# The sample tokens' stages shifted by half an iteration in a fused two-layer recurrent decoder step

**Profile.** The page is one execution under the profiler, slowest core; times in us unless marked ns, Lnnn a source line. Parts: engine busy times, 40 slices in busy tenths (PEclk is TensorE's granted clock), DMA queues, the critical chain, the costliest instruction groups (busy, mean ns, idle before and its releaser), DMA issues.

```text
span 953.7 us, 23913 instructions; the slowest of 8 cores (924.8 to 953.7 us)
## 1 busy us (share of the span) xinstructions
PE 772.9 (81%) x8238; PEld 523.5 (55%) x8238; DVE 604.9 (63%) x1157; ACT 485.8 (51%) x919; POOL 315.3 (33%) x404
## 2 busy tenths in 40 slices
PE   1530748999989988998979899999899889889584
PEld 1320535767565746565656558576657556575431
DVE  4899417663757394757647375848567685867554
ACT  3241517563735554554545365747547564656443
POOL 6867212222212344354212112122122554541220
PEclk9755868999989989989989989999889989999777
DMA  9992943253434526365469653041403365341202
GB/s 183 206 227 43 148 79 62 66 141 86 101 106 68 170 73 187 84 199 136 153 203 164 207 168 106 7 149 24 139 18 139 68 173 115 113 110 42 76 20 91
DMA packets 113286, 110.91 MB, mean 116 GB/s; under 512 B 78512, under 2 KB 87616, under 8 KB 112416
## 3 DMA queue, kind: packets, MB, share of 16 engines
q0 software_dynamic: 10128, 33.28, 18.5%
q10 hardware_dynamic: 16768, 54.83, 16.3%
q1 hardware_dynamic: 86272, 21.27, 10.4%
HBM read 96.57 MB, written 38.77 MB: 142 GB/s over the span
## 4 chain that ended last, share of the span: by engine, by line
PE 55%; DVE 14%; DMA 12%; issue 8%; ACT 4%; POOL 3%; SPq 2%; ACTq 1%; DVEq 1%; POOLq 0%
PE P_bank L372 40%; PE Q_bank L372 13%; DMA U<-scr_u 4%; DVE wout L762 3%; DMA scr_g<-g 2%; DMA y<-xo 2%; DMA xt<-xp 1%; SPq L1109 1%; DMA gF<-scr_g 1%; POOL rs L1694 1%; DVE attG L1394 1%; PE P_bank L415 1%; DVE xo L1511 1%; DVE mixT L762 1%; DVE mixT L1600 1%
## 5 line engine op out<-in xcount | busy, mean ns | idle before, releaser
L372 PE MATMUL P_bank<-hT,win 128*128 128x256 bf16 x2432 | 298.6, 280 | 17.5 <-ACT up L1178 7.1
L372 PEld LDWEIGHTS P_bank<-hT,win 128*128 128x128 bf16 x2432 | 236.9, 100 | 60.9 <-issue 21.1
L372 PE MATMUL P_bank<-wout,mixT 128*128 128x512 bf16 x512 | 129.2, 413 | 7.8 <-DVE mixT L1407 5.2
L372 PE MATMUL P_bank<-win,hT 128*128 128x512 bf16 (+1 forms) x512 | 108.3, 367 | 0.0
L372 PEld LDWEIGHTS P_bank<-wout,mixT 128*128 128x128 bf16 x512 | 51.7, 105 | 78.1 <-issue 32.2
L1694 POOL TENSOR_TENSOR rs<-rs,sz 128x512 f32<-128x512 f32 x48 | 57.8, 1207 | 89.2 <-ACT rs L1317 89.2
L372 PEld LDWEIGHTS P_bank<-win,hT 128*128 128x128 bf16 x512 | 52.7, 107 | 39.5 <-issue 17.3
L1600 DVE SCALAR_TENSOR_TENSOR mixT<-Q_bank,pp,rs 128x256 bf16<-128x256 f32 x96 | 41.5, 478 | 45.4 <-POOL rs L1694 45.4
L1638 POOL CAST SbH<-S 128x192 bf16<-128x192 f32 x48 | 17.9, 374 | 146.4 <-DVE S L1437 146.4
L1377 DVE TENSOR_TENSOR hT<-P_bank,pp 128x1024 bf16<-128x1024 bf16 x32 | 39.1, 1223 | 36.6 <-PE P_bank L415 36.2
L415 PE MATMUL P_bank<-kb_sb,xs 128*128 128x128 bf16 x256 | 21.4, 231 | 47.6 <-DVE kg L1527 25.8
(11 more groups left out here) (299 smaller groups left out, 1579.4 us busy)
## 6 DMA issues: line engine op xcount, KB each, us to landing
xo<-xp ACTq DMA_DIRECT2D x16, 512.0 KB, 6.2
y<-xo ACTq DMA_DIRECT2D x16, 512.0 KB, 6.5
xt<-y ACTq DMA_DIRECT2D x16, 512.0 KB, 5.4
xt<-xp ACTq DMA_DIRECT2D x14, 512.0 KB, 5.0
xo<-y ACTq DMA_DIRECT2D x14, 512.0 KB, 5.8
yp<-xo ACTq DMA_DIRECT2D x14, 512.0 KB, 2.8
win<-w_in POOLq DMA_DIRECT2D x9, 512.0 KB, 14.7
win<-wb_in ACTq DMA_DIRECT2D x9, 512.0 KB, 6.2
```

The lines of the kernel that those rows point to most:

```text
L372: return pe.matmul(out, lhsT=lhsT, rhs=rhs, start=start, stop=stop, skip_group_check=True)
```

**Timings so far.**

| | before |
|---|---|
| time, median of 3 runs | 961.09 us (957.73 to 975.01) |
| the profiled execution's own time | 954.72 us |
| its span, slowest of 8 cores | 953.7 us (cores 924.8 to 953.7) |
| TensorE busy | 772.9 us, 81% |
| VectorE busy | 604.9 us, 63% |
| ScalarE busy | 485.8 us, 51% |
| GpSimd busy | 315.3 us, 33% |
| chain of waits: TensorE, VectorE, DMA, issue | 55%, 14%, 12%, 8% of the span |
| chain of waits: ScalarE, GpSimd | 4%, 3% |
| granted TensorE clock, mean of each core | 0.878 to 0.898 |

**Reference program.**

```python
def mixer_layer(x, s_hg, s_gla, s_re, s_im, ...):
    h = rmsnorm(x, norm_g)
    p = jnp.einsum('btd,de->bte', h, w_in).astype(f32)
    qa, fa, ia, za, qb, kb, vb, zb, rb, uc, zc = jnp.split(p, _split_points(), axis=-1)
    ...
    o_a, s_hg_new = gated_recurrence(q_a, k_a, ia, log_f, s_hg)      # S = a S + k v^T ; o = S^T q
    o_a = head_rmsnorm(o_a, hg_norm_g) * silu(za)
    o_b, s_gla_new = gated_recurrence(qb * B_DK ** -0.5, kb, vb, log_g, s_gla)
    o_b = head_rmsnorm(o_b, gla_norm_g) * silu(zb)
    y_c, s_re_new, s_im_new = s5_ssm(uc, ..., s_re, s_im)
    y_c = gelu(y_c); o_c = y_c * sigmoid(y_c @ w_glu + b_glu) * silu(zc)
    return x + concat([o_a, o_b, o_c]) @ w_out, s_hg_new, s_gla_new, s_re_new, s_im_new
```

**Change tried.** The stages of the sample tokens move by half an iteration. The pieces j = 1 and 3 of the states, which were summed, cast, multiplied and stored at the end of iterations S5 and S6, are summed after `dve_attG` of the next iteration (S6, S7), and their store and the next load stand ahead of `pool_states`. The pieces j = 0, 2 and 4 keep their iteration, but are summed on VectorE after `dve_qk`, cast on ScalarE behind the exponentials, multiplied on TensorE behind `pe_v(b, 0)` into a bank of ring P (the odd pieces stay in Q), and multiplied on GpSimd behind `pool_states`; the load that follows them is issued between `pool_states0` and `pool_rz`. The S5 products move from the end of S3 to the middle of S4, and the transfers of the S5 result with the first load of a state from S4 to the begin of S5, behind `pool_zin` and `pool_zcs`. `pool_s_move` goes behind the same two. No arithmetic is added or taken away.

```diff
--- before.py
+++ after.py
@@ -314,6 +314,9 @@
             if ino:
                 P.plan("out00", o)
                 P.plan("out01", o)
+            for k in (6, 7):
+                if at(it, k) is not None:
+                    Q.plan("s_o", (at(it, k), 2 * (k - 6) + 1))
             if at(it, 2) is not None:
                 Q.plan("s_hT", at(it, 2))
             if at(it, 8) is not None:
@@ -321,17 +324,20 @@
             if ino:
                 P.plan("out10", o)
                 P.plan("out11", o)
+            if at(it, 4) is not None:
+                Q.plan("s_V", at(it, 4))
+                Q.plan("s_y", at(it, 4))
             if inb:
                 P.plan("qkA", b)
                 P.plan("qkB", b)
+            if ina:
+                for j in range(3):
+                    Q.plan("o%d" % j, a)
+            if inb:
+                P.plan("v0", b)
             for k in (5, 6, 7):
                 if at(it, k) is not None:
-                    Q.plan("s_o", (at(it, k), 2 * (k - 5)))
-            if ina:
-                for j in range(3):
-                    Q.plan("o%d" % j, a)
-            if inb:
-                P.plan("v0", b)
+                    P.plan("s_o", (at(it, k), 2 * (k - 5)))
             if ina:
                 Q.plan("sm0", a)
             if inx:
@@ -358,12 +364,6 @@
                 P.plan("s_in", at(it, 2))
                 P.plan("s_v0", at(it, 2))
                 P.plan("s_v1", at(it, 2))
-            if at(it, 3) is not None:
-                Q.plan("s_V", at(it, 3))
-                Q.plan("s_y", at(it, 3))
-            for k in (5, 6):
-                if at(it, k) is not None:
-                    Q.plan("s_o", (at(it, k), 2 * (k - 5) + 1))
             if at(it, 8) is not None:
                 P.plan("s_o0", at(it, 8))
                 P.plan("s_o1", at(it, 8))
@@ -682,8 +682,9 @@
 
         def pe_s_o(l, j):
             pe.wait_ge(sm["a_sbf"], 5 * l + j + 1)
-            pe.wait_ge(*Q.before("s_o", (l, j)))
-            ps = Q.bank("s_o", (l, j))
+            R = P if j % 2 == 0 else Q
+            pe.wait_ge(*R.before("s_o", (l, j)))
+            ps = R.bank("s_o", (l, j))
             sbv = SB[:, 0:512].bitcast(BF16).rearrange("p (b v) -> p b v", b=16)
             for b in range(16):
                 if j < 3:
@@ -697,7 +698,7 @@
                     for e in range(2):
                         r = slice(32 * e, 32 * e + 32)
                         ins = mm(ps[e * 64:(e + 1) * 64, b:b + 1], sbv[r, b, :], sbm[r, 64 + b:65 + b], True, True)
-            ins.then_inc(Q.full, 1)
+            ins.then_inc(R.full, 1)
 
         def pe_s_sm(l):
             pe.wait_ge(sm["a_sq"], l + 1)
@@ -1707,7 +1708,7 @@
             else:
                 for hf in range(2):
                     act.wait_ge(*P.emptied("s_o%d" % hf, 0))
-                act.wait_ge(*Q.filled("s_o", (0, 4)))
+                act.wait_ge(*P.filled("s_o", (0, 4)))
             act.activation(out=SB[0:16, 0:512].bitcast(BF16), in_=SA[0:16, :], func=AF.Square, accum_out=sst[:, 0:1]).then_inc(sm["a_xsq"], 1)
             act.wait_ge(sm["a_xsq"], 3 * l + 1)
             act.activation(out=sst[:, 1:2], in_=sst[:, 0:1], func=AF.Ln, scale=1.0 / D, bias=EPS).then_inc(sm["a_xsq"], 1)
@@ -1862,7 +1863,7 @@
                 pool.wait_ge(*Q.emptied("s_hT", l))
             else:
                 pool.wait_ge(sm["a_Sst"], 16 * n)
-                pool.wait_ge(*Q.filled("s_o", (l, j - 1)))
+                pool.wait_ge(*(P if j % 2 == 1 else Q).filled("s_o", (l, j - 1)))
             r = 128 if j < 4 else 64
             src = st_hg[l, j] if j < 3 else (st_ga[l] if j == 3 else st_gb[l])
             pool.dma_start(out=SA[0:r, :], in_=src).then_inc(sm["a_S"], 16)
@@ -1910,14 +1911,15 @@
             pool.wait_ge(sm["a_sbf"], 5 * l + j + 1)
 
         def dve_s_so(l, j):
-            dve.wait_ge(*Q.filled("s_o", (l, j)))
+            R = P if j % 2 == 0 else Q
+            dve.wait_ge(*R.filled("s_o", (l, j)))
             u0, n = (j, 1) if j < 3 else ((3, 2) if j == 3 else (5, 1))
-            dve.tensor_copy(out=so[:, u0:u0 + n, :].rearrange("p u b -> p (u b)"), in_=Q.bank("s_o", (l, j))[:, 0:n * 16]
-                            ).then_inc(Q.done("s_o", (l, j)), 1)
+            dve.tensor_copy(out=so[:, u0:u0 + n, :].rearrange("p u b -> p (u b)"), in_=R.bank("s_o", (l, j))[:, 0:n * 16]
+                            ).then_inc(R.done("s_o", (l, j)), 1)
 
         def dve_s_sq(l):
             for j in range(5):
-                dve.wait_ge(*Q.emptied("s_o", (l, j)))
+                dve.wait_ge(*(P if j % 2 == 0 else Q).emptied("s_o", (l, j)))
             sof = so[:, :, :].rearrange("p u b -> p (u b)")
             dve.tensor_tensor(out=sbm[:, 96:192], in0=sof, in1=sof, op=ALU.mult).then_inc(sm["a_sq"], 1)
 
@@ -2046,12 +2048,12 @@
                 act_s_rs(S8)
             if it == NB + 1:
                 act_s_fin()
+            if inb:
+                act_gexps(b)
+                act_exps(b)
             for j, sl in ((0, S5), (2, S6), (4, S7)):
                 if sl is not None:
                     act_s_cast(sl, j)
-            if inb:
-                act_gexps(b)
-                act_exps(b)
             if ina:
                 act_sq(a, 0)
                 act_sq(a, 1)
@@ -2119,12 +2121,6 @@
                     act_w("zc", "zc")
 
 
-            if S4 is not None:
-                dve_s_s5(S4)
-            if S6 is not None:
-                dve_s_so(S6, 1)
-            if S7 is not None:
-                dve_s_so(S7, 3)
             if S9 is not None:
                 dve_s_out(S9)
             if ina:
@@ -2139,6 +2135,10 @@
                 dve_gelu(a)
             if ina:
                 dve_attG(a)
+            for j, sl in ((1, S6), (3, S7)):
+                if sl is not None:
+                    dve_s_sum(sl, j)
+                    dve_s_cast(sl, j)
             if a == NB - 1:
                 dve_gelu2(a)
             if S3 is not None:
@@ -2156,9 +2156,6 @@
                 dve_states2(a)
                 if a % 8 == 7:
                     dve_xfin(a // 8)
-            for j, sl in ((0, S5), (2, S6), (4, S7)):
-                if sl is not None:
-                    dve_s_sum(sl, j)
             if inb:
                 dve_gscan(b)
             if S2 is not None:
@@ -2179,7 +2176,12 @@
                 dve_qk(b)
             for j, sl in ((0, S5), (2, S6), (4, S7)):
                 if sl is not None:
+                    dve_s_sum(sl, j)
+            for j, sl in ((1, S6), (3, S7)):
+                if sl is not None:
                     dve_s_so(sl, j)
+            if S4 is not None:
+                dve_s_s5(S4)
             if S8 is not None:
                 dve_s_mix(S8)
             if 8 <= o < NB - 2:
@@ -2187,12 +2189,11 @@
             if inx:
                 dve_hT(x, 0)
                 dve_x(x, 1)
+            for j, sl in ((0, S5), (2, S6), (4, S7)):
+                if sl is not None:
+                    dve_s_so(sl, j)
             if ina:
                 dve_mix(a, 0)
-            for j, sl in ((1, S5), (3, S6)):
-                if sl is not None:
-                    dve_s_sum(sl, j)
-                    dve_s_cast(sl, j)
             if inx:
                 dve_hT(x, 1)
             if ina:
@@ -2225,14 +2226,20 @@
                 pool_weights(0)
             if S1 == 0:
                 pool_s_x(0)
+            if ina:
+                pool_zin(a)
+                pool_zcs(a)
             if S3 is not None:
                 pool_s_move(S3)
-            if ina:
-                pool_zin(a)
-                pool_zcs(a)
-            for j, sl in ((0, S5), (2, S6), (4, S7)):
+            if S5 is not None:
+                pool_s_xn(S5)
+                pool_s_g(S5)
+                pool_s_gF(S5)
+                pool_s_load(S5, 0)
+            for j, sl in ((1, S6), (3, S7)):
                 if sl is not None:
-                    pool_s_mul(sl, j)
+                    pool_s_store(sl, j)
+                    pool_s_load(sl, j + 1)
             if S8 is not None:
                 pool_s_xr(S8)
             if S9 == 0:
@@ -2243,29 +2250,24 @@
                 pool_weights(it)
             if it == 8:
                 pool_weights(5)
-            if S4 is not None:
-                pool_s_xn(S4)
+            for j, sl in ((0, S5), (2, S6), (4, S7)):
+                if sl is not None:
+                    pool_s_mul(sl, j)
+            if inb:
+                pool_dcp(b)
             for j, sl in ((0, S5), (2, S6), (4, S7)):
                 if sl is not None:
                     pool_s_store(sl, j)
-                    if j < 4:
-                        pool_s_load(sl, j + 1)
-            if inb:
-                pool_dcp(b)
+            if ina:
+                pool_states0(a)
+            for j, sl in ((0, S5), (2, S6)):
+                if sl is not None:
+                    pool_s_load(sl, j + 1)
+            if ina:
+                pool_rz(a)
```

(45 more changed lines are left out.)

**Effect.** The edit cost 2.1% of the run time.

The changed kernel is slower: 977.8 us (median of 4 runs, 972.45 to 985.9) against 959.41 us before (955.18 to 975.01, 4 runs); the ratio is 1.021, with a 95% interval of 1.0171 to 1.0248. The interval holds no ratio of 1, so the change costs time; whether it costs more than 2% is within it. The forecast was 950 us. Some executions of any kernel run in a slower state of the chip: the ratios and intervals leave these out, the medians of the times hold them.

A forecast was written before the change was run, and what follows sets the result against it. TensorE was taken to carry the chain over most of the span, held up by late GpSimd prompt work in sample-stage iterations. Gains of 26 us (12 + 14) less 15 us leave 11: 961 - 11 = 950 us, range 928 to 972.

The forecast's parts named there:

- a gain of 26 us: Both layers: 12 us at the iteration begins plus 14 us ahead of the gate of the head normalisation.
- The gain of 12 us at the begins: GpSimd's transfers and loads moved behind the zz work free about 8 us per layer, 6 on the chain: 12 us.
- The gain of 14 us ahead of the gate: Ahead of the head normalisation's gate, 7.1 us of transfer and 2.9 us of GpSimd product go; with layer 0, 14 us.
- The cost of 15 us in the middle: Late sum and cast delay ScalarE's squares, TensorE's product waits, a load precedes the gate: 2.5 us in each of six iterations.
- The case of the other side: ScalarE's wait delays squares, value evictions and gate in full, 28 us over six iterations; gain only 14 us: 975 us.

**Why the prediction was wrong.**

It forecast 950 us, a gain of 26 us (12 at the begins, 14 ahead of the gate) against a cost of 15 us in the middle of six iterations; the kernel took 977.8 us, 2.1% more than before. The gain at the begins came. What failed is the rest: behind the S5 scan of an iteration the prediction had a cost of 15 us less a gain of 14, a loss of 1 us, and there the six iterations that hold the state pieces (5 to 7 and 13 to 15) grew by 40.7 us, as means over the cores.

**The main cause.** The sample tokens' work, moved into the middle of iterations 5 to 7 and 13 to 15, lies across the chain that runs from the updates of the prompt states over VectorE's two scans (`gb` of 128x512 and `bb` of 128x768) and its key product (`kt`) to the gate of the head normalisation. In sum these six grew by 26.0 us (25.4 by the medians). The largest single piece is GpSimd's product of a state (1.9 us for each of two tiles) beside VectorE: it stretches two scans and a copy, 11.4 us in the six iterations, and the updates of the prompt states, 4.9 us. With three of five of these products cut to a sixteenth of their columns and all else as changed, VectorE's scans and updates were back at their old lengths (but for 0.1 us of `gb` in 13 and 15), the six iterations were 16.1 us shorter and the loss was gone (ratio to before 1.0001, 0.9973 to 1.0029). The same cut in the kernel before gave 0.9899 (0.9782 to 1.0017); so the new place costs about 1.1% by the ratios, with an uncertainty as large, and 14.5 us or 1.5% by the lengths of the iterations. The other pieces are the wait for the casts of the prompt states and the waits ahead of the gate, below. TensorE's own busy time in the six iterations also rose, from 276.6 to 286.9 us, at a granted clock of 0.87 in place of 0.91 and 0.92; no run separates this from the waits.

**The gain of 12 us at the begins.** The prediction took 5.6 us of transfers ahead of the work on zz, and the 2 us of each later load, as time on the chain, and counted 12 us. This held, as far as the runs show it: from the copy of the S5 product to the S5 scan the six iterations took 17.1 us in place of 31.8, 14.7 us less, of which iterations 5 and 13 have 5.3 us each. At the scan `gb` they were still 3.8 and 3.7 us ahead of the kernel before; their middle then lost it again, so that as wholes they took 53.6 and 53.0 us in place of 53.6 and 53.7. With the three orders mended and the products short, these two iterations took 44.8 us each. A second gain was not in the sum: the S5 products of the sample at the end of S3 had VectorE wait 2.58 us for TensorE between two iterations. Moved alone, they made the kernel 0.74% faster (ratio 0.9926, 0.9882 to 0.997), 7 us.

**The gain of 14 us ahead of the gate.** This step failed. From the end of the key product `kt` to the first product of the gate the six iterations took 56.0 us in place of 42.9. A transfer and a product were taken away from there, and the prediction saw the next load come, but priced it as 2 us of issue. It waits for the store of the piece before it to land, or for TensorE's product of that piece: in iteration 6 the store was issued at 408.71 us, the load at 415.97, and the gate came at 419.15, 6.6 us after its operand at 412.55. In iterations 13 and 14 the gate was only 0.6 to 1.6 us late, so this wait is mainly one of layer 0. The store took 6.64 us from issue to landing in the chain of waits. The Trainium skill's page "DMA: Bandwidth & Descriptors" (section Anatomy of one DMA) gives a fixed part of about 2 us to each transfer, most of it the receipt of the write. The trace has more than that. Nor was the gate a gain once freed: with gate and load swapped the kernel took 977.57 us, because the piece's products then came late and held up the work on zz of the next iteration: the stretch before the gate fell by 9.7 us and the one ahead of the S5 scan grew by 19.6. With the late cast and product out of the way as well, the stretch before the gate fell to 36.8 us, and with the casts of the prompt states put first too, to 29.9, which is 13.0 less than before and about the size that the prediction had.

**The cost of 15 us in the middle.** This step failed as well. The mechanism named, ScalarE's squares behind a late sum and cast, is there: 4.43 us idle ahead of the cast in iteration 6. The term, 2.5 us for each of six iterations, was too small, and it left two things out. The load that in 6 and 7 stands ahead of GpSimd's casts of the prompt states waits for TensorE's product of the sample, and VectorE idles 2.58 us for these casts in iteration 7; with the casts put first the ratio went from 1.021 to 1.011, and the stretch from S5 scan to `gb` from 123.2 to 113.7 us (109.6 before). And VectorE's instructions are stretched: `gb` 2.92 us in place of 1.22, `bb` 2.81 in place of 1.75, one update of a prompt state 1.93 in place of 0.36. The case of the other side, 975 us by squares delayed in full, was near in time, but that is luck in part: it had a smaller gain and one cause, where the runs show three. Cast and product of the sample out of the way gave 2.3% on top of the gate, and 1.4% on top of gate and casts, where the intervals touch.

The parts do not add up one by one, since a wait that is taken away lets the next one show. With the three orders mended (gate first, casts first, cast on VectorE and the product two steps later) the kernel took 945.59 us, ratio 0.988 (0.9805 to 0.9956): the shift of the stages itself was no mistake, its order in the middle was.

**Why a GpSimd product stretches a scan.** In iteration 7 GpSimd's product started at 459.45 us and ended at 461.51; the scan started at 459.68 and ended at 462.60, 1.70 us later than one that has no company. GpSimd stretches as well: its second product there took 2.80 us, in iteration 6 3.34, in place of 1.90. The ends fit a strict turn-taking, in which the one that comes second runs at its own length once the other is done: for the scan 461.51 + 1.22 = 462.73 (measured 462.60), for GpSimd's second product 462.60 + 1.90 = 464.50 (464.29), for the next scan 464.29 + 1.75 = 466.04 (465.91). The Trainium skill's page "SBUF — State Buffer" (section Who interferes with whom) has a VectorE instruction with two SBUF inputs contend with a GpSimd instruction that reads SBUF, through a shared read interface. The trace agrees: both inputs of `gb`, `bb` and the state update lie in SBUF, and `gb` takes 2.92 us beside a long product and 1.22 beside a short one, while the addition of a PSUM bank to `xo` kept its 0.66 us at 462.53, within GpSimd's product. A copy with one SBUF input, `xs`, was stretched too (1.74 in place of 0.74), so two inputs are not the only case. The Trainium skill's page "SBUF — State Buffer" (section SBUF: two separate sides) also has it that whoever starts first keeps the shared pair of ports for the whole instruction and the other fully blocks. The sums above agree with that, though no run here moved the starts one by one.

**What to carry to other kernels.**

Work of a side task isn't free in the middle of an iteration because its engine looks idle there: ask which engine reads the same memory beside it, and what in the engine's fixed order waits behind it. When a hand-over (store, load into the same buffer) is moved, price it with the store's landing and the product it waits for, and not with its issue. Compare lengths of iterations by one event that all have, and cut them at a few more: this gave the place of the loss at once, and showed gains that the total and even the whole iterations had hidden.

**What the runs showed of the hardware.**

- A VectorE scan of 128x512 took 2.92 us in place of 1.22 while GpSimd multiplied two tiles in SBUF, the scan of 128x768 2.81 in place of 1.75, a product of 128x768 in bf16 (`kt`, in the run with the casts first) 2.65 in place of 0.95, and a copy with a scalar (`xs`, one SBUF tensor) 1.74 in place of 0.74. Small instructions wait as long: a product of 128x192 took 1.93 us in place of 0.36, one of 128x32 (in the kernel before) 1.75 in place of 0.19. GpSimd's product of 128x1024 took up to 3.34 us in place of 1.90.
- VectorE's additions of a PSUM bank to `xo` (128x512) that lay within such a GpSimd product took 0.66 to 0.67 us on every core, as elsewhere.
- The store of a state piece (128 x 1024 f32) from GpSimd in the middle of iteration 6 took 6.64 us to land; in iteration 5 of the kernel before, such a store was issued at 350.82 us and the load that waited for it at 354.51.
- The granted clock was lower in the changed kernel, in which TensorE waits more: the medians of the two dies went from 0.884 and 0.889 to 0.879 and 0.875, and the mean of the same 128x256 product from 280 to 284 ns (slowest core of each). In iterations 5 to 7 the clock was 0.87 in place of 0.91, in 13 to 15 0.87 in place of 0.92, and with the short products 0.90 in both.
